# An MoE layer kernel: router loads moved earlier, the choice of experts shortened, the last output added in rows, and expert 30's second matrix put inside expert 31's first

## The edit

SyncE loads expert 31's chunks 0 to 3, then expert 30's second matrix, then expert 31's chunks 4 to 7; TensorE computes expert 30's second product after chunk 3 of expert 31's first. The router's six small loads are issued by GpSimd after the prompt's state is stored instead of after the sample's. The choice uses match_replace instead of a count of ties. Expert 0's choice is built before the number of passes is worked out, and TensorE reads that number after the first gather. Two roots on unused values load ScalarE's table early. The sums in `acc` are added in rows to PSUM by TensorE in the middle of expert 31's second product, and the last expert's output is added to them there; its spread into `acc`, VectorE's addition and the transposes are gone.

```diff
@@ -548,8 +548,12 @@
                         v, e = sp.snap(q * NE + e2 * 2 + (u + 20)), sp.snap(e2 * 2 + (u + 20))
                         load_gate_up(sp.snap(v + 1), sp.snap(e + 1))
                         load_down(v, e, u)
-                load_gate_up(v0 + (NE - 1), NE - 1)
+                for j in range(4):
+                    up_chunk(v0 + (NE - 1), NE - 1, j)
                 load_down(v0 + (NE - 2), NE - 2, 0)
+                for j in range(4, KD):
+                    up_chunk(v0 + (NE - 1), NE - 1, j)
+                expert_biases(v0 + (NE - 1), NE - 1)
                 load_down(v0 + (NE - 1), NE - 1, 1)
@@ -710,6 +714,12 @@
                     for half in range(2):
                         pool.dma_start(ssm_prompt[0, 0].rearrange("(h e) k v -> e k h v", e=2)[half], St[half * 64:half * 64 + 64, :, :])\
                             .then_inc(S("pool_stored"), 16)
+                    pool.wait_ge(S("pool_stored"), 16 * 5)
+                    pool.wait_ge(*after("sS_scaled", 4))
+                    pool.dma_start(brt, b_router[0].partition_broadcast(P)).then_inc(S("moe_small"), 16)
+                    pool.dma_start(wr, w_router[0].rearrange("(k p) n -> p k n", p=P)).then_inc(S("moe_small"), 16)
+                    for r in range(4):
+                        pool.dma_start(bdn[r * NE:(r + 1) * NE, :], b_down[0, :, r * 256:(r + 1) * 256]).then_inc(S("moe_small"), 16)
             pool.wait_ge(S("sS_ready"), 4)
...
             pool.wait_ge(S("pool_stored"), 16 * 7)
-            pool.dma_start(brt, b_router[0].partition_broadcast(P)).then_inc(S("moe_small"), 16)
-            pool.dma_start(wr, w_router[0].rearrange("(k p) n -> p k n", p=P)).then_inc(S("moe_small"), 16)
-            for r in range(4):
-                pool.dma_start(bdn[r * NE:(r + 1) * NE, :], b_down[0, :, r * 256:(r + 1) * 256]).then_inc(S("moe_small"), 16)
             pool.wait_ge(S("x1_ps"), KD)
...
+                if m == KD - 1:
+                    link(act.activation(ssq[:, 7:8], ssq[:, 6:7], ACT.Sqrt))
                 signal(act.activation(sq[:, m % 2, :], acc[:, m, :], ACT.Square), "sq_ready")
...
+                link(act.activation(ssq[:, 7:8], ssq[:, 6:7], ACT.Sqrt))
                 y_out(v0 + (NE - 1))
             for j, (c0, w) in enumerate(TOK):
                 act.wait_ge(S("yT_ps"), j + 1)
-                link(act.activation(sqs2[0:w, :], bank_pair[(1, 0, 2)[j]][0:w, :], ACT.Square, accum_out=ssq[0:w, j:j + 1]))
...
+            pe.wait_ge(*after("before_ready", 1))
             pe.wait_ge(*after("sel_ready", 1))
             pe.wait_ge(*after("rinv_ready", 1))
             mm(bank[4][:, 0:2 * NE], before[:, :], sel[:, 0:2, :], True, False, skip_group_check=True)
-            mm(bank[4][:, NE:3 * NE], ones[:, :], sel[:, 0:1, :].to_broadcast([P, 2, NE]), False, False, skip_group_check=True)
-            mm(bank[4][:, 2 * NE:3 * NE], ones[:, :], sel[:, 1, :], False, False, skip_group_check=True)
+            mm(bank[4][:, NE:4 * NE], ones[:, :], sel[:, 0:1, :].to_broadcast([P, 3, NE]), False, False, skip_group_check=True)
+            mm(bank[4][:, 2 * NE:4 * NE], ones[:, :], sel[:, 1:2, :].to_broadcast([P, 2, NE]), False, False, skip_group_check=True)
             mm(bank[4][:, 2 * NE:3 * NE], before[0:NS, :], sel[0:NS, 2, :], False, True, skip_group_check=True)
-            mm(bank[4][0:1, 3 * NE:4 * NE], ones[:, 0:1], sel[:, 0, :], False, False, skip_group_check=True)
-            mm(bank[4][0:1, 3 * NE:4 * NE], ones[:, 0:1], sel[:, 1, :], False, False, skip_group_check=True)
             mm(bank[4][0:1, 3 * NE:4 * NE], ones[0:NS, 0:1], sel[0:NS, 2, :], False, True, skip_group_check=True)\
                 .then_inc(S("rank_ps"), 1)
             pe.wait_ge(*after("prob_ready", 1))
             for j, (c0, w) in enumerate(TOK):
                 last = tr(bank[5][:, c0:c0 + w], prob4[0:w, j, :, :].rearrange("p r e -> p (r e)"), w)
             last.then_inc(S("probT_ps"), 1)
-            pe.wait_ge(*after("passes_known", 1))
-            passes = pe.value_load(npass[0:1, 0:1], min_val=1, max_val=MAX_PASSES)
+            passes = pe.alloc_register("pe_passes")
+            pe.reg_mov(passes, 1)
             pe.sem_inc(S("SwT_ps"), 1)
...
-            def down(v, home, turns):
+            def down(v, home, turns, sums_to_rows=None):
 
                 pe.wait_ge(S("actT_ready"), v + 1)
                 pe.wait_ge(S("yx_ready"), v + 1)
                 for k in range(KD):
+                    if k == 4 and sums_to_rows:
+                        sums_to_rows()
                     if k % 2 == 0:
...
                 gather(g0)
+                pe.wait_ge(*after("passes_known", 1))
+                passes_now = pe.value_load(npass[0:1, 0:1], min_val=1, max_val=MAX_PASSES)
+                pe.reg_mov(passes, passes_now)
                 transpose_tokens(g0)
...
-                def expert(v, g, home, turns):
+                def expert(v, g, home, turns, down_between=False):
                     transpose_act(v)
                     gate_up(v + 1, g + 1,
-                            {1: lambda: spread(v), 5: lambda: (pe.wait_ge(S("y_added"), v * 4 + 4), transpose_choice(v)),
+                            {1: lambda: spread(v), 3: lambda: (pe.wait_ge(S("y_added"), v * 4 + 4), down(v, home, turns)) if down_between else None, 5: lambda: (pe.wait_ge(S("y_added"), v * 4 + 4), transpose_choice(v)),
                              6: lambda: gather(g + 2, v + 1)})
                     transpose_tokens(g + 2)
-                    down(v, home, turns)
+                    if not down_between:
...
-                expert(pe.snap(q * NE + (NE - 2)), pe.snap(q * (NE + 1) + (NE - 2)), 0, pe.snap(q * (NE // 2) + NE // 2))
+                expert(pe.snap(q * NE + (NE - 2)), pe.snap(q * (NE + 1) + (NE - 2)), 0, pe.snap(q * (NE // 2) + NE // 2), True)
                 last_v = v0 + (NE - 1)
                 transpose_act(last_v)
                 spread(last_v)
                 pe.wait_ge(S("y_added"), last_v * 4 + 4)
-                down(last_v, 1, pe.snap(q * (NE // 2) + NE // 2))
+                def sums_to_rows():
+
+                    pe.wait_ge(S("y_added"), last_v * 4 + 5)
+                    for j, (c0, w) in enumerate(TOK):
+                        for m in range(KD):
+                            mm(bank_pair[(1, 0, 3)[j]][0:w, m * P:(m + 1) * P], acc[:, m, c0:c0 + w], ident[:, :], m % 4 == 0, False,
+                               skip_group_check=True)
+
+                down(last_v, 1, pe.snap(q * (NE // 2) + NE // 2), sums_to_rows)
                 transpose_choice(last_v)
...
-            for c in range(4):
-                if c == 3:
-                    pe.wait_ge(S("y_added"), last_v * 4 + 2)
+            for j, (c0, w) in enumerate(TOK):
                 for hf in range(2):
-                    last = mm(bank[SPREAD_AT[c] + hf][:, 0:NT], yx[half_rows[hf], c * P:(c + 1) * P], SwT[half_rows[hf], 0:NT])
-                last.then_inc(S("add_ps"), 1)
-            for j, (c0, w) in enumerate(TOK):
-                for c in range(4):
-                    if j == 0:
-                        pe.wait_ge(S("y_added"), last_v * 4 + (c + 2))
-                    for m in (c, c + 4):
-                        last = tr(bank_pair[(1, 0, 2)[j]][0:w, m * P:(m + 1) * P], acc[:, m, c0:c0 + w], P)
+                    last = mm(bank_pair[(1, 0, 3)[j]][0:w, hf * HALF:(hf + 1) * HALF], SwT[half_rows[hf], c0:c0 + w], yx[half_rows[hf], :],
+                              False, True, skip_group_check=True)
                 last.then_inc(S("yT_ps"), 1)
...
-            gt, eq, cum = rt[:, 0:3, :], rt2[:, 0:3, :], rt3[:, 0:3, :]
+            gt, rest = rt[:, 0:3, :], rt2[:, 0:3, :]
             signal(ve.tensor_tensor(gt, logit, every(top3[:, :, 0:1]), ALU.subtract), "lsub_ready")
-            link(ve.tensor_tensor(eq, logit, every(top3[:, :, 3:4]), ALU.is_equal))
-            link(ve.tensor_tensor(sel, logit, every(top3[:, :, 3:4]), ALU.is_gt))
-            link(ve.reduce_sum(need[:, :, 0:1], sel, AX))
-            link(ve.tensor_scalar(need[:, :, 1:2], need[:, :, 0:1], -1.0, float(TOPK), ALU.mult, ALU.add))
+            ve.wait_ge(*after("lsub_ready", 1))
+            link(ve.memset(top3[:, :, TOPK:8], -TAKEN))
             for j in range(3):
-                link(ve.tensor_tensor_scan(cum[:, j, :], ones[:, 0:NE], eq[:, j, :], 0.0, ALU.mult, ALU.add))
-            link(ve.tensor_tensor(cum, cum, every(need[:, :, 1:2]), ALU.is_le))
-            link(ve.tensor_tensor(eq, eq, cum, ALU.mult))
-            signal(ve.tensor_tensor(sel, sel, eq, ALU.add), "sel_ready")
+                link(ve.match_replace(rest[:, j, :], top3[:, j, :], logit[:, j, :], TAKEN))
+            signal(ve.tensor_tensor(sel, logit, rest, ALU.is_gt), "sel_ready")
...
             link(ve.tensor_scalar(slotcol[:, :, 0:NE], slotcol[:, :, 0:NE], -1.0, None, ALU.add))
+            first_choice()
             link(ve.reduce_max(cntf[0:1, 0:1], bank[4][0:1, 3 * NE:4 * NE], AX))
```

(83 more changed lines are left out.)

## The program it belongs to

```python
xp = merge_out(xp, o_g, o_d, o_m, gates, w_branch, w_out)      # x + merged @ w_out
xp = xp + moe(rms_norm(xp, norm_ffn), w_router, b_router, w_gate_up, b_gate_up, w_down, b_down)
y = rms_norm(xp, norm_final)

def moe(x, ...):                       # x: 264 tokens x 1024
    logits = x @ w_router + b_router   # 32 experts
    top_val, top_e = lax.top_k(logits, 4)
    probs = softmax(top_val)
    # for every expert e, on the tokens that chose it:
    gu = xe @ w_gu[e] + b_gu[e]        # w_gu[e]: 1024 x 2048 f32, 8 MB
    gate, up = split(gu)
    glu = min(gate, 7) * sigmoid(1.702 * min(gate, 7))
    y_e = ((clip(up, -7, 7) + 1) * glu) @ w_dn[e] + b_dn[e]   # w_dn[e]: 1024 x 1024 f32, 4 MB
    # y = sum over the chosen experts of prob * y_e
```

## Where the time went without the edit

| what | us |
|---|---|
| median of 3 runs | 1561.8 |
| the profiled execution, its own time | 1562.65 |
| its span in the trace | 1561.0 |
| TensorE busy | 1477.4 (95%) |
| mean DMA rate, 600 to 1522 us | about 418 GB/s |
| `sel_ready`: the last of the choice's VectorE operations starts, lasts | 584.37, 0.26 |
| rank matmuls on TensorE | 584.68 to 587.22 |
| VectorE's `choice(0)` starts | 588.75 |
| table load of ScalarE ahead of the router's root (L1035) | 577.97, 1.28 |
| first Square of the last normalisation (L1088) starts | 1551.75 |
| table load of ScalarE ahead of the last root (L1089) | 1552.88, 1.28 |

### Its profile

One profiled execution on the slowest core, in us unless ns is written; L12 is line 12 of the kernel. 1 busy time (PEld: TensorE's weight loads), 2 busy tenths in 40 slices (PEclk: granted clock), 3 DMA queues, 4 the chain that ended last, 5 costly groups with the idle time before them and its releaser, 6 DMA issues.

```text
span 1561.0 us, 23928 instructions
## 1 busy us (share of the span) xinstructions
PE 1477.4 (95%) x8804; PEld 726.7 (47%) x8804; DVE 523.0 (34%) x1134; ACT 248.3 (16%) x531; POOL 138.7 (9%) x247
## 2 busy tenths in 40 slices
PE   6999999999999798999999999999999999999997
PEld 5666766676887582333333333333333333333333
DVE  1196866523543222222222222221212222222223
ACT  3123554301012021011010010011001011001002
POOL 5200441320311200000000000000000000000000
PEclk9999999999999997999999999999999999999999
DMA  9544554564123647999999999999999999999994
GB/s 277 178 170 160 159 163 144 188 159 139 56 77 129 189 190 305 364 418 417 416 418 419 415 418 419 417 417 419 418 415 421 416 418 419 417 417 419 418 415 160
DMA packets 113485, 483.70 MB, mean 310 GB/s; under 512 B 16037, under 2 KB 20749, under 8 KB 80648
## 3 DMA queue, kind: packets, MB, share of 16 engines
q1 hardware_dynamic: 97744, 450.58, 72.2%
q0 software_dynamic: 9664, 27.24, 5.9%
q10 hardware_dynamic: 6016, 5.07, 1.1%
HBM read 478.86 MB, written 4.08 MB: 309 GB/s over the span
## 4 chain that ended last, share of the span: by engine, by line
PE 60%; DMA 19%; SPq 13%; DVE 3%; issue 2%; ACT 1%; POOL 0%; ACTq 0%; DVEq 0%; POOLq 0%
PE bank L1096 56%; DMA arena<-in_w_gate_up_dram 15%; SPq L497 6%; SPq L480 5%; PE bank L1099 4%; DMA arena<-in_w_down_dram 3%; SPq L486 1%; DVE arena L2078 1%; DMA out_dram<-arena 1%; DMA arena<-in_b_down_dram 0%; DVE arena L2070 0%; DMA arena<-in_x_sample_dram 0%; DVE arena L2548 0%; ACT arena L749 0%; DVE arena L2498 0%
## 5 line engine op out<-in xcount | busy, mean ns | idle before, releaser
L1096 PE MATMUL bank<-arena 128*64 128x512 f32 (+11 forms) x7574 | 1352.4, 457 | 61.0 <-DMA arena<-in_w_gate_up_dram 28.0
L1096 PEld LDWEIGHTS bank<-arena 128*64 128x64 f32 (+7 forms) x7574 | 618.8, 151 | 701.5 <-issue 511.9
L2498 DVE TENSOR_TENSOR arena<-arena,bank 128x528 f32<-128x528 f32 x132 | 84.1, 699 | 329.3 <-PE bank L1096 329.3
L1099 PEld LDWEIGHTS bank<-ident,arena 128*128 128x128 f32 (+5 forms) x784 | 86.2, 140 | 111.2 <-issue 92.9
L1099 PE MATMUL bank<-ident,arena 128*128 128x128 f32 (+5 forms) x784 | 125.4, 282 | 11.3 <-POOLq L588 5.8
L1051 ACT ACTIVATE arena<-bank 128x512 f32<-128x512 f32 x33 | 19.7, 597 | 600.0 <-PE bank L1096 600.0
L2484 DVE TENSOR_SCALAR arena<-bank 128x512 f32<-128x512 f32 x32 | 22.1, 692 | 198.2 <-PE bank L1096 198.2
L2479 DVE COPY arena<-bank 128x264 f32<-128x264 f32 x32 | 13.9, 433 | 158.2 <-PE bank L1099 158.2
L1068 ACT ACTIVATE arena<-bank 128x512 f32<-128x512 f32 x32 | 19.1, 598 | 194.8 <-PE bank L1096 194.8
L642 POOL DMA_DIRECT2D arena<-in_cache_k_dram x64 | 34.5, 540 | 51.3 <-issue 50.1
L1096 PE MATMUL bank<-arena,ones 1*64 1x512 f32 (+2 forms) x266 | 36.4, 601 | 0.0
(11 more groups left out here) (334 smaller groups left out, 589.1 us busy)
## 6 DMA issues: line engine op xcount, KB each, us to landing
arena<-in_w_gate_up_dram SPq DMA_DIRECT2D x256, 1024.0 KB, 19.8
arena<-in_w_down_dram SPq DMA_DIRECT2D x128, 1024.0 KB, 23.4
arena<-in_w_in_dram SPq DMA_DIRECT2D x12, 2048.0 KB, 9.2
arena<-in_cache_k_dram POOLq DMA_DIRECT2D x64, 128.0 KB, 2.4
arena<-in_cache_v_dram POOLq DMA_DIRECT2D x40, 128.0 KB, 2.8
arena<-in_w_mem_kv_dram SPq DMA_DIRECT2D x2, 2048.0 KB, 8.1
arena<-in_cache_mem_k_dram POOLq DMA_DIRECT2D x8, 512.0 KB, 6.5
arena<-in_w_branch_dram SPq DMA_DIRECT2D x2, 2048.0 KB, 9.1
```

The lines of the kernel that those rows point to most:

```text
L1096: return pe.matmul(out, lhsT, rhs, start=start, stop=stop, **kw)
L1099: return pe.transpose(out, in_, ident[0:m, 0:m])
L2498: ve.tensor_tensor(at, at, both(SPREAD_AT[c]), ALU.add).then_inc(S("y_added"), 1)
```

## Expected

The prediction took the kernel from 600 us on as bound by an expert-weight stream at about 418 GB/s, started by TensorE. Start 12.5 us earlier less an end 4 longer made about 8.5 us faster: 1553.3 us, range 1547.5 to 1557.5.

## On the chip

Faster: a run takes 0.7% less time than it did.

The changed kernel takes 1550.7 us (median of 4 runs, 1550.09 to 1551.04) against 1562.05 us for the kernel before (4 runs): ratio 0.993, 95% interval 0.9915 to 0.9945. The span of the profiled execution is 1548.5 us, 12.5 less than before. By the medians the gain is 11.3 us: of the two profiled executions the one of the kernel before was among its slower ones and the one of the changed kernel its fastest. Every ratio here is worked out from fast runs, against the kernel before measured again beside it (1561.8 to 1562.05 us), and need not be the quotient of two medians to the last digit.

What follows compares the result with a forecast made beforehand.

Steps and rivals of the forecast that it cites:

- a stream of weights that starts 12.5 us earlier: Router's stage: early loads, choice, pass count order, rank step and table load together start the expert weight stream 12.5 us earlier.
- an end that is 4 us longer: Last stage: 4.7 us gained, 4.3 lost to the new expert order, about 4.5 to the sums; end 4 us longer.
- 9.4 had been forecast: Router stage: early loads remove TensorE's 7.03 us wait and the slow 22 matmuls (6.92 against 4.54), 9.4 us.
- the forecast's first step: Stream's start: about 418 GB/s, nothing moves between 598 and 602 us, so router-stage gains come through one for one.
- 3.4 us for the shorter choice, the order of choice and pass count, the rank step and the table load: Way to the stream: choice about 1.5 us, its order before the pass count and smaller rank step 1.5, root's table 0.4.
- 4.3 us: End: expert 31's last products 1.94 us, gather and bias 2, and activation in the open, less 0.6; 4.3 lost.
- The 0.6: End: 0.6 us taken off the loss from the new expert order, for one output copy.
- the activation in the open: End: expert 31's activation, 1526.45 to 1529.37 us, hidden before, stands in the open; part of 4.3 us lost.
- not about 4.5: Middle of the 7.09 us last product: the sums' 24 matmuls cost about 4.5 us more, all chunks having landed.
- 3.3 us, as forecast: Tail: sums in rows remove about 3.4 of 4.5 us between the last choice and the first Square.
- The early table load: Tail: a table load of 1.28 us is removed, part of 4.7 us gained at the end.
- The forecast way to a slower kernel: Small loads hold up GpSimd's outer-product work, most of the 12.5 us is lost: 1565 us; slower 0.03.

## Looking back

### Why the prediction was right in sum, and wrong in two of its terms

The forecast was 1553.3 us, from a stream of weights that starts 12.5 us earlier and an end that is 4 us longer. Measured were 1550.7 us, inside the range of 1547.5 to 1557.5.

**The main cause: the router's six small loads, issued early.** Put alone on the kernel before, they give 1550.7 us against 1561.75 (ratio 0.9923, interval 0.9907 to 0.994), which is the whole gain; taken out of the changed kernel, they leave no gain at all (ratio 1.0006, interval 0.9996 to 1.0015). They remove a wait of 7.03 us and the slow matmuls behind it (6.92 us for 22 instead of 4.54). The last block of the output projection ended 10.2 us earlier, of which 0.7 had come before this stage; 9.4 had been forecast. This step was right. All the other parts together bring nothing net: they make the way from the output projection to the stream's start about 7 us shorter and the end about 7 us longer.

**What starts the stream counts one for one.** This was the forecast's first step, read from a DMA rate of 0 just before the stream's start. It held in all eight traces: between the first load of expert 1 and TensorE's wait for expert 31's first chunk lie 904.9 to 906.6 us, whatever the kernel did before and after. (The rate before was 413 GB/s on average between 600 and 1522 us, not about 418; no term hangs on it.)

**The way from the last block to the stream's start was mis-sized.** Forecast were 3.4 us for the shorter choice, the order of choice and pass count, the rank step and the table load; with the 9.4 of the loads these terms make 12.8, where the forecast wrote 12.5. Measured were 8.4 (24.7 us before, 16.3 after).

The path to the gather became 3.6 us shorter, close to the forecast, but the clock is in this figure too, both ways. The choice was ready 1.6 us sooner after the last block, of which 0.7 came through, as 24 transposes ahead of the rank step took 4.51 us in the changed kernel at a clock that read 0.50 in 571 to 573 us, and 2.84 before. From the start of the rank step to the gather it took 5.3 us at a clock that fell to 0.50 before, 4.2 with the old choice at the high clock, and 2.4 to 2.6 with the new one.

The rest, 4.8 us from the gather to the stream's start, is TensorE's clock: the instructions are the same. Before, TensorE stopped for 2.33 us ahead of the rank matmuls and for 1.89 us ahead of the gather; the clock read 1.00 until 583 us, 0.77 until 586 and 0.50 from there. The gather took 5.58 us, and expert 0's first products ran at the low level too. After the change the gather took 2.94 us at 1.00. With the old choice put back and the early loads kept, the gather took 5.58 us again, the clock read 0.71 in the window ahead of it and 0.50 from there to 589 us, and the kernel took 1557.8 us. With the loads late again and the new choice kept, the gather took 2.94 us. So the high clock comes from the choice's part, not from the loads. How much it gives differs from trace to trace: in the four other kernels with the new choice the clock read 0.50 to 0.52 in one window of 2 us shortly behind the gather, and the last block lay 17.2 to 17.7 us ahead of the stream's start; about 1 us of the 8.4 belongs to this one execution.

The Trainium skill, "TensorE: Matmul & The Clock Gate", part 1, "What's actually happening", has the clock at one of two levels by how busy the engine has been recently. The traces agree on the two levels: the longer stretches read 0.50 and 1.00, and values between are what a window shows that lies across a change from the one to the other.

**The end was mis-sized: 6.9 us longer instead of 4.** Between the wait for expert 31's first chunk and the end of the span lie 53.6 us before and 60.5 after.

- The new order of the last two experts costs most. Moving expert 30's second matrix ahead of expert 31's last four chunks puts those chunks where the stream ends, and the gather, the last products, the activation, its transposes and their copy, which had run while expert 30's matrix was landing, then stand in the open. Forecast were 4.3 us: 2.0 for the gather and the biases, 2.9 for the activation, less 0.6 for an output copy that would be out of the way. With the old order put back the kernel took 1543.6 us, 7.1 less than with the change, of which the end accounts for 5.7. From the wait for expert 31's first chunk to the spread of expert 30's output lie 33.7 us instead of 28.9, 4.8 more: the products of the last chunk, whichever expert's it is, end 29.2 us behind that wait instead of 27.4, and from their end to the spread lie 4.5 us instead of 1.5. The 0.6 did not come: from the transposes to the spread there are 1.54 us after and 1.53 before, as that copy had run beside the transposes. So the step that was mis-sized is the activation in the open, 3.1 us instead of 2.3.
- To that come 0.9 us that the forecast had no term for: the spread and the first half of the product took 7.2 us instead of 6.3, at a granted clock of 0.50 in 1524 to 1526 us, behind a stop of TensorE of 2.40 us. It is not certain that this belongs to the new order: in the kernel without the sums the same stop was followed by a clock of 1.00.
- The sums in rows took 5.68 us of TensorE, not about 4.5. They would be free only if TensorE had to wait for the last chunks at that point, and it did not: DMA had fallen to 3 GB/s in 1524 to 1530 us. What they save behind the last choice was 3.3 us, as forecast (from the last choice's transposes to the first Square 2.4 us instead of 5.7). With them taken out the kernel took 1548.8 us, which the intervals do not separate from the changed kernel; the trace shows the end 3.3 us shorter, of which 2.4 are the sums and 0.9 the clock, which stayed high there.
- The early table load was worth what had been forecast: between the reading of the sum of squares and the root lay 1.32 us before and 0.03 after. The Trainium skill, "ScalarE: Activation LUTs", "What ACT_TABLE_LOAD costs", gives about 1283 ns for the load, which the rows show (1.28 us), and some 1380 ns of drain with it. The gap that went was 1.29 us, the load alone; here the measurement decides.

The two errors, 5.0 us too little for the stream's start and 2.9 too little for the end, cancelled in part. That the sum came out within 2.6 us of the measured time (within 4.0 by the spans, 12.5 us gained against 8.5) is partly luck. The forecast way to a slower kernel, that the loads would hold up GpSimd's products for the sample's state, did not occur: those were issued as before, at 514.33 and 517.31 us against 515.07 and 518.05.

### What to carry to other kernels

When a long stream of loads starts only when some first computation has run, every microsecond in front of it is worth a microsecond at the end, so small loads that this computation needs belong well ahead of it. A change of the order at the end of a stream is judged by what stands behind the last byte: here it was better to load first the matrix whose result needs the longer chain of further steps (4.8 to 5.7 us at the end), and work moved "into a wait" has to be checked against whether that wait exists. A combined change whose total is good can carry parts that cost: here the kernel with both parts of the end put back took 1542.7 us, 8 less than the whole.

### What the runs showed of the hardware that was not expected

A short stop of TensorE can cost more in the matmuls behind it than by itself. In the kernel before and in the two other kernels with the old choice the engine stopped for about 2 us right before the first gather, and the gather took 5.58 us; with the new choice it stopped for 0.3 to 0.6 us there, and the gather took 2.94 us in all five traces that have it. The stream started 23.5 to 24.7 us behind the last block of the output projection with the old choice and 16.3 to 17.7 with the new, 5.8 to 8.4 us sooner.

The length of the stop does not settle it. At the end a stop of 2.40 us stands in all four kernels with the new order of the last experts; in three of them the clock fell behind it, to 0.50 to 0.54 in a window of 2 us, and in the one without the sums it stayed at 1.00. No run changed a stop and nothing else, so what lets the clock fall here stays open.

48 matmul instructions of 128 columns, each with a weight load of its own, took 5.68 us in all four traces that have them, 118 ns each; the 24 transposes that they replace took 3.4 us (1.02, a gap of 0.18 and 2.18).
